# A decoder layer on eight cores: token groups laid out quarter by quarter in DRAM

### Which function is being tuned?

```python
h = rmsnorm(x, g_mix_pre); proj = h @ w_in          # pool 1024 | q 1024 | k 1024 | v 1024
pool_out = pool_mix(u, ...); attn = dilated_attention(q, k, v)   # 8 heads of 128
x = x + rmsnorm(concat(pool_out, attn) @ w_out, g_mix_post)
x = x + rmsnorm(memory_attention(rmsnorm(x, g_mem_pre), mem_k, mem_v, w_xq, w_xo), g_mem_post)
hf = square(relu(rmsnorm(x, g_ffn_pre) @ w_ff1))    # 2048 -> 8192
x = x + rmsnorm(hf @ w_ff2, g_ffn_post)
```

### Which lines change?

The arrays `xm`, `xp`, `memx`, the scratch `x1_d` and the output `o_y` become `[128, 16 * tokens]`, in which each quarter (four chunks) of each token group is one contiguous run a partition. `xm` is given twice: in the groups of 384, 384 and 260 (`xm`), and in the row groups of 256, 256, 256 and 260 (`xm_r`). The SBUF tiles, the order of the transfers and the second scratch `x2_d` stay as they are.

```diff
+def _grouped(x, groups):
+    return np.concatenate([x[:, 4 * q:4 * q + 4, lo:hi].reshape(128, -1) for lo, hi in groups for q in range(4)], axis=1)
+
+def _piece(ap, lo, n, q):
+    return ap[:, 16 * lo + 4 * q * n:16 * lo + 4 * q * n + 4 * n].rearrange("p (c t) -> p c t", t=n)
...
-        m["xm"] = _rows_first(np.concatenate([xp_all[b, half * 1024:(half + 1) * 1024], xs_all[cs4, 0]]))
-        m["xp"] = _rows_first(xp_all[b, 0:1024]) if half == 1 else np.zeros((128, 16, 1024), np.float32)
-        m["memx"] = _rows_first(f(inp["mem_prompt"])[b])
+        xm = _rows_first(np.concatenate([xp_all[b, half * 1024:(half + 1) * 1024], xs_all[cs4, 0]]))
+        m["xm"] = _grouped(xm, GROUPS)
+        m["xm_r"] = _grouped(xm, GP)
+        m["xp"] = _grouped(_rows_first(xp_all[b, 0:1024]), [(0, 384), (384, 768), (768, 1024)]) if half == 1 else np.zeros((128, 16384), np.float32)
+        m["memx"] = _grouped(_rows_first(f(inp["mem_prompt"])[b]), [(0, 256)])
...
-        self.x1_d = nc.dram_tensor("x1_scr", [128, 16, NT], F32).ap()
+        self.x1_d = nc.dram_tensor("x1_scr", [128, 16 * NT], F32).ap()
...
-        self.nc.sync.dma_start(out=self.x[slot][:, :, 0:n], in_=d[:, 4 * q:4 * q + 4, lo:lo + n]).then_inc(self.d_x[slot].up(g, q), 16)
+        self.nc.sync.dma_start(out=self.x[slot][:, :, 0:n], in_=_piece(d, lo, n, q)).then_inc(self.d_x[slot].up(g, q), 16)
...
-        src = self.xm if kind == "1" else self.x1_d
-        sp.dma_start(out=self.xr[k % 2][:, :, 0:hi - lo], in_=src[:, 4 * q:4 * q + 4, lo:hi]).then_inc(self.d_xr[k % 2].up(k), 16)
+        src = self.xm_r if kind == "1" else self.x1_d
+        sp.dma_start(out=self.xr[k % 2][:, :, 0:hi - lo], in_=_piece(src, lo, hi - lo, q)).then_inc(self.d_xr[k % 2].up(k), 16)
...
-                sp.dma_start(out=self.x1_d[:, 4 * q:4 * q + 4, lo:hi], in_=y[:, 4 * q:4 * q + 4, 0:hi - lo]).then_inc(self.d_x1[q].up(g), 16)
+                sp.dma_start(out=_piece(self.x1_d, lo, hi - lo, q), in_=y[:, 4 * q:4 * q + 4, 0:hi - lo]).then_inc(self.d_x1[q].up(g), 16)
...
-            sp.dma_start(out=self.o_y[:, 4 * q:4 * q + 4, lo:hi], in_=self.Y[q // 2][:, q % 2 * 4:q % 2 * 4 + 4, lo:hi]).then_inc(self.d_y[k % 2].up(k), 16)
+            sp.dma_start(out=_piece(self.o_y, lo, hi - lo, q), in_=self.Y[q // 2][:, q % 2 * 4:q % 2 * 4 + 4, lo:hi]).then_inc(self.d_y[k % 2].up(k), 16)
```

More of the change, by code:

```diff
@@ L195, in __init__ @@
         do = lambda n, s: nc.dram_tensor(n, list(s), F32, kind="ExternalOutput").ap()
-        self.xm = di("xm", (128, 16, NT)); self.xp = di("xp", (128, 16, 1024)); self.memx = di("memx", (128, 16, 256))
+        self.xm = di("xm", (128, 16 * NT)); self.xm_r = di("xm_r", (128, 16 * NT)); self.xp = di("xp", (128, 16384)); self.memx = di("memx", (128, 4096))
         self.w_in_l = di("w_in_l", (32, 128, 2048)); self.w_out_l = di("w_out_l", (16, 128, 2048))
@@ L204, in __init__ @@
         self.cs_d = di("cs", (128, 2, 2052))
-        self.o_y = do("o_y", (128, 16, NT)); self.o_k = do("o_k", (1024, NT)); self.o_v = do("o_v", (1024, 1024))
+        self.o_y = do("o_y", (128, 16 * NT)); self.o_k = do("o_k", (1024, NT)); self.o_v = do("o_v", (1024, 1024))
         self.o_vs = do("o_vs", (128, 32)); self.o_pool = do("o_pool", (128, 120)); self.o_pools = do("o_pools", (128, 8, 4, 15))
@@ L2094, in _tokens_first @@
 def _tokens_first(a):
-    return np.ascontiguousarray(a.reshape(128, 16, -1).transpose(2, 1, 0)).reshape(-1, D)
+    out = []
+    for lo, hi in GROUPS:
+        out.append(a[:, 16 * lo:16 * hi].reshape(128, 16, hi - lo).transpose(2, 1, 0).reshape(-1, D))
+    return np.concatenate(out)
 def _assemble(results):
```

### Where does the old version spend its time?

The page is one execution under the profiler, slowest core; times in us unless marked ns, Lnnn a source line. Parts: engine busy times, 40 slices in busy tenths (PEclk is TensorE's granted clock), DMA queues, the critical chain, the costliest instruction groups (busy, mean ns, idle before and its releaser), DMA issues.

```text
span 1924.5 us, 32122 instructions; the slowest of 8 cores (1896.3 to 1924.5 us)
## 1 busy us (share of the span) xinstructions
PE 1627.9 (85%) x11952; PEld 1116.2 (58%) x11952; DVE 672.3 (35%) x1372; ACT 533.5 (28%) x1016; POOL 67.7 (4%) x135
## 2 busy tenths in 40 slices
PE   0799996786459399883677999999999999999995
PEld 0356563453348388772545666666666666666654
DVE  0332222362023115451642044433334444333156
ACT  1223231100135234652643511122221112222211
POOL 1000002100100000000000000000000000000000
PEclk9999998897779699997888999999999999999997
DMA  9945449974797634459455543344334424433436
GB/s 185 229 129 161 146 117 183 177 53 115 133 202 155 108 67 115 126 125 199 105 141 114 109 88 72 61 88 88 61 72 88 82 56 83 88 69 64 127 93 177
DMA packets 127975, 224.01 MB, mean 116 GB/s; under 512 B 10320, under 2 KB 107600, under 8 KB 123472
## 3 DMA queue, kind: packets, MB, share of 16 engines
q0 software_dynamic: 17696, 113.97, 33.2%
q1 hardware_dynamic: 110128, 107.99, 21.2%
HBM read 290.36 MB, written 45.54 MB: 175 GB/s over the span
## 4 chain that ended last, share of the span: by engine, by line
PE 75%; DMA 10%; DVE 6%; SPq 3%; ACT 3%; issue 2%; another core or an unknown queue 2%; ACTq 0%; DVEq 0%; POOL 0%; POOLq 0%
PE bank L965 23%; PE bank L996 19%; PE bank L612 6%; PE bank L625 6%; PE bank L797 5%; PE bank L1010 4%; SPq L1972 3%; DMA x<-xp 3%; DMA xr<-xm 2%; PE bank L692 2%; PE bank L597 2%; PE bank L680 2%; PE bank L737 1%; DMA vbufB<-v_scr 1%
## 5 line engine op out<-in xcount | busy, mean ns | idle before, releaser
L965 PE MATMUL bank<-mixed,w 128*128 128x384 bf16 (+1 forms) x3072 | 454.0, 310 | 18.4 <-DVE mixed L1638 18.4
L965 PEld LDWEIGHTS bank<-mixed,w 128*128 128x128 bf16 x3072 | 300.5, 98 | 167.3 <-issue 21.4
L996 PE MATMUL bank<-hid,w 128*128 128x384 bf16 (+1 forms) x2496 | 364.7, 308 | 0.0
L996 PEld LDWEIGHTS bank<-hid,w 128*128 128x128 bf16 x2496 | 243.3, 97 | 119.4
L1731 DVE TENSOR_TENSOR YA<-YA,bank 128x384 f32<-128x384 f32 (+1 forms) x288 | 138.3, 508 | 408.0 <-PE bank L996 398.8
L1364 ACT ACTIVATE rl<-bank 128x384 f32<-128x384 f32 (+1 forms) x192 | 87.5, 455 | 585.8 <-PE bank L965 585.8
L1731 DVE TENSOR_TENSOR YB<-YB,bank 128x384 f32<-128x384 f32 (+1 forms) x288 | 138.4, 509 | 29.3 <-PE bank L996 20.0
L612 PE MATMUL bank<-hT,wall 128*128 128x384 bf16 (+2 forms) x832 | 127.9, 313 | 20.7 <-DVE hT L1426 20.7
L797 PE MATMUL bank<-mixed,wo 128*128 128x256 bf16 (+1 forms) x1024 | 119.9, 277 | 3.6 <-DVE mixed L1597 3.6
L625 PE MATMUL bank<-wall,hT 128*128 128x512 bf16 x544 | 120.2, 383 | 0.0
L612 PEld LDWEIGHTS bank<-hT,wall 128*128 128x128 bf16 x832 | 82.3, 99 | 63.2 <-issue 26.0
(11 more groups left out here) (148 smaller groups left out, 1259.0 us busy)
## 6 DMA issues: line engine op xcount, KB each, us to landing
w<-w_ff_l POOLq DMA_DIRECT2D x32, 2048.0 KB, 14.8
wall<-w_in_l POOLq DMA_DIRECT2D x32, 512.0 KB, 38.5
x_scr<-Y SPq DMA_DIRECT2D x24, 512.0 KB, 7.5
wo<-w_out_l POOLq DMA_DIRECT2D x16, 512.0 KB, 20.8
x<-xp SPq DMA_DIRECT2D x8, 768.0 KB, 39.7
x<-xm SPq DMA_DIRECT2D x8, 768.0 KB, 8.6
vbufA<-v_scr SPq DMA_DIRECT2D x6, 1024.0 KB, 15.5
vbufB<-v_scr SPq DMA_DIRECT2D x6, 1024.0 KB, 41.3
```

Of the source, the lines that this page charges most:

```text
L965: m = pe.matmul(out=bk[:, 0:hi - lo], lhsT=w[:, ft, c, :], rhs=self.mixed[:, c, lo:hi], start=(c == 0), stop=(c == 15))
L996: m = pe.matmul(out=bk[:, 0:hi - lo], lhsT=self.w2[k % 4][:, cc, dc * 128:(dc + 1) * 128], rhs=self.hid[j % 3][:, cc, lo:hi], start=(cc == ...
```

### What were the times without the change?

| | us |
|---|---|
| median of three runs | 1923.09 (1921.17 to 1924.01) |
| profiled execution | 1925.5, span of its slowest core 1924.5 |
| PE busy | 1627.9 (85%) |
| DVE / ACT busy | 672.3 / 533.5 |
| chain that ended last | PE 75%, DMA 10%, DVE 6%, ACT 3% |
| in it: `x<-xp`, `xr<-xm` | 3%, 2% |
| SyncE's queue | 110128 packets, 107.99 MB |
| GpSimd's queue | 17696 packets, 113.97 MB |

### What happened to the run time?

The edit saved 1.2% of the run time.

The changed kernel took 1902.54 us (median of four runs, 1890.42 to 1911.07), beside 1922.80 us before (1921.17 to 1924.01): ratio 0.9884, 95% interval 0.9835 to 0.9934. It is faster by 20 us, not by the 34 us forecast, and lies inside the stated range. The runs after scatter more than those before (20.7 us from the lowest to the highest, beside 2.8).

The account below looks back on a forecast made before the run. The prediction took two transfer-bound stretches to matter, the first token group and the last row group, with the rest mostly matmuls that stay. It summed 1923 - 24 - 10 = 1889 us, range 1872 to 1912.

Parts of the forecast that it names:

- The sharing by pieces: First token group: two queues alternate piece by piece; 6 KB pieces give x 140 GB/s, 3.1 MB in 23 us, not 49.
- Weights are slowed; I allow 2 us: First token group: weights slow down but are consumed one chunk per unit; 2 us allowed, leaving a gain of 24 us.
- the term: Start, first token group: x lands in 23 us instead of 49, 2 us allowed for weights; gain 24 us.
- Last row group, 10 us: Last row group: larger pieces land quarters 2 and 3 sooner; gain 8 us, or up to 25; 10 taken.
- the two terms of the sum, 24 and 10 us: Gains claimed for the start (first token group), 24 us, and for the last row group, 10 us.

### Why was the prediction right, and where it was wrong?

**The main cause.** The kernel became 20 us faster (ratio 0.9884, 0.9835 to 0.9934) because the 384-token loads of `x`, those of the first group above all, are one piece of 6144 B a partition instead of four of 1536 B. SyncE's `x` and GpSimd's weights share full DMA engines, and larger pieces give `x` a larger share (in the first 52 us SyncE's queue moved 3.5 MB before and 6.7 after, the weights' 6.1 and 4.4, on the slowest cores), so its fourth quarter is squared at 25.0 us instead of 52.9 and TensorE starts on the keys at 31.8 instead of 59.7 us. With all of the projection's loads, and nothing else, in the new layout the ratio was 0.9887 (0.9855 to 0.9918); with 256 unused bytes between the chunks, and so the old pieces in the new place, it was 1.0014 (0.9992 to 1.0037), and the fourth quarter was squared at 51.6 us.

**The sharing by pieces: right.** The forecast was that the two queues take turns piece by piece, so that `x` would flow at 140 GB/s and 3.1 MB take 23 us. Quarters of 0.79 MB landed 5.5 us apart, 143 GB/s, and the wait was 22.2 us. The Trainium skill, "DMA: Bandwidth & Descriptors", section "Queues, rings and completion order", says that each DMA engine serves its queues in turn and changes only between packets. The trace agrees that the queues take turns: beside the 4 KB weight pieces, quarters with 1536 B pieces came 13.8 us apart and with 6144 B pieces 5.5 us apart. How many pieces one turn holds is not shown: some 1,190 pieces of `x` passed beside 1,050 of weights in 32 us before, which fits one piece each as well as a few each.

**"Weights are slowed; I allow 2 us": wrong, and the largest miss.** The start won 28 us; 16.4 were left when the first value projection began and 10.8 when the projection ended. The engines were already 103% busy from 20 to 52 us, so `x` came sooner mostly by pushing weights back (the rate rose from 191 to 217 GB/s only), and the value projection waits for its first four chunks together. The last of the four landed at 72.4 us instead of 60.5 (means of eight cores, from the landings in the traces). In the new kernel TensorE waited 12.7 us for value weights, before it waited for none. By 75 us the engines of the slowest core had moved 14.5 MB before and 14.9 MB after (rates of the windows times their lengths): nearly the same bytes in another order. With six of the eight value weight chunks not loaded (3.1 MB less), the first values began at 61.6 us and the last at 309.6, instead of 72.5 and 326.4: nothing was given back. A second suspect was cleared: SyncE was held 46 us issuing the third group's loads, with the key stores behind them, but with the stores issued first the ratio stayed at 0.9877, TensorE waited 13.7 us for value weights and the first values began at 75.2 us. With hindsight, the term should have been capped by the weights' arrival: the first values began at 88.9 us before and could not begin ahead of 72.4, which is 16 us, not 24. How the 5.6 us lost after that divide among weights, stores and later loads is not separated.

**"Last row group, 10 us": the path was right, the turns were mis-sized.** Quarters are counted from 1 here, from 0 in the forecast. It took 1.4 us for a turn of the two queues: quarter 3 of that group's rows would land 11 us after its load was issued, and quarter 4, behind quarter 1's store in the same queue, 22 us later, 8 us sooner than before. With the pieces of 4160 B beside weight pieces of 16 KB a turn took about 2 us (quarter 3 landed after 16.0 us, with 8 pieces an engine). On the slowest core quarter 4 landed 25.5 us after quarter 3, at 888.9 us, and the last weights of the other queue at 888.5: it ended with the weights, as quarter 3 had before (904.8 and 904.0 us). From the issue of quarter 3's load to the update of quarter 4 it was 41.5 us in both kernels. The stage from the output projection's last matmul to the MLP's first fell from 109.8 to 108.5 us on the mean of the cores, 1 us and not 10, and with the row transfers alone changed the ratio was 0.9992 (0.9970 to 1.0013). Issuing quarter 4's load ahead of that store cut the stage to 101.1 us, which shows that the store held it up.

**Not foreseen: attention.** The stage from attention's first matmul to the output projection's first became shorter by 8 us on the mean of the cores (182.1 to 174.1), which offset part of the loss. Its matmuls did not change (107.7 and 107.4 us busy); the wait for the value tiles fell from 39.1 to 33.2 us, with 164 GB/s moved in that stretch instead of 157. Both test kernels in which the first group landed as late as before had 183 and 184 us there, and the five kernels with the early start 168 to 177, one execution each. The size is uncertain: over the four runs of the changed kernel the mean of the eight cores' times went from 1872.9 to 1894.5 us. The cause stays open. That the cores, which arrive less in step after the early start, disturb one another less there would fit, but it was only argued, not tested.

**The total.** 28 - 17 + 1 for the rows, + 8 for attention and + 5 in other stages gives 25 us on the mean of the cores of one execution; the time is that of the slowest core, median of four runs, where 20 are left. So the range held and the side was right, but the two terms of the sum, 24 and 10 us, brought 11 and 1, and some 13 us that were not in it made up for part of that: that the time fell inside the range is partly luck.

### What carries over to other kernels?

Where two DMA queues shared full engines here, the size of a queue's pieces set its share; to hasten one transfer, make its run contiguous on both sides, as one broken side keeps the small pieces. Then ask what it pushes back: add up the bytes that must have landed by the next use, and cap the gain by that sum over the measured rate. That rate is no constant: from 52 to 75 us the slowest core's engines moved 215 GB/s before and 165 after, full both times. When the first of several queued transfers gets quicker, look at the next one in the same queue, and put loads that someone waits for ahead of stores that nobody does.

### What did the runs show of the hardware?

- A 384-token quarter beside 4 KB weight pieces: 13.8 us with 1536 B pieces, 5.5 us with 6144 B pieces. The engines together moved 191 GB/s in the first case and 217 in the second (20 to 52 us), so most of the difference is share and not rate. With four 1536 B pieces again, each 256 B from the next in DRAM, it was 14.1 us.
- Issuing is not free when the queue is full: four load issues held SyncE for 46 us (32 to 78 us), where four take about 2 us at the start. With the key stores first, six of those took 31.6 us instead.
- The same stretch of attention took 155 to 193 us on different cores and executions, with 19 to 50 us of it spent waiting for value tiles.
